# A hybrid decoder layer with product-key experts: no gathered rows beside the gate tables, the last tables stored in three parts, and a new order of loads in the dense stretch

## The chip, the cores and the metric

One NeuronCore of a Trainium2 chip runs the whole layer in one launch. The time is the device time of that core in microseconds (us), lower is better. The engines are TensorE (PE, with its weight loads as PEld), VectorE (DVE), ScalarE (ACT), GpSimd (POOL) and SyncE (SP), which only issues transfers; 16 DMA engines move the data for all of them.

## What is computed

The reference, cut to what matters (1024 tokens, width 1024, 8 heads, 128 keys, 16384 experts):

```python
h = h + mixers(rmsnorm(h)) @ w_out                  # pooling and short convolution
xf = rmsnorm(h)
q = (xf @ w_query).reshape(T, 8, 2, 128)
s = einsum('thpc,hpkc->thpk', q, sub_keys)          # 128 scores for each half
s1, i1 = top_k(s[:, :, 0], 16); s2, i2 = top_k(s[:, :, 1], 16)
top_s, pos = top_k(all_pair_sums(s1, s2), 16)       # 16 experts for each head
gates = softmax(top_s)                              # 128 experts for a token
act = gelu(einsum('tkd,td->tk', expert_u[idx], xf))
h = h + einsum('tk,tkd->td', gates * act, expert_v[idx])
out = rmsnorm(h, norm_final_g)
```

## The kernel before

Tokens lie in 8 tiles of 128. Four of the tiles (512 tokens) are *dense*: TensorE computes all 16384 experts for them, and a table of gates, zero for most experts, picks out what counts. The other four are *gathered*: GpSimd fetches the 128 rows of expert_u and then of expert_v for every token with one indirect DMA for each k (128 rows of 4 KB, 0.52 MB), and VectorE does the dot product (L1176) or the weighted sum (L1187). One such fetch with its VectorE instruction is called a *row* below; there are 1024. They pass through a ring of 8 buffers (`ring`), and POOL (L669) waits until VectorE has used the row 8 before.

The stages:

1. *Mixing* (to about 655 us): projections, mixers, queries and scores, in the hand-written order `steps`. VectorE ranks the scores beside it and takes the first 64 rows. Towards its end POOL also scatters the gates of one dense tile into the tables in HBM (L640).
2. *Tables* (about 655 to 831 us): the tables of the other three dense tiles, in 48 batches of 8 tokens. A batch b needs two sets of one-hot matrices: the first is made by VectorE for even b (L1453) and by ScalarE for odd b (L975, L977), the second always by VectorE (L1457, 8 instructions). TensorE multiplies them (L788), ScalarE copies the product to SBUF (L999), and every fourth batch SP stores 2 MB of tables to `gate_tables` (L568). After batches 5, 13, 21, 29, 37 and 45 TensorE also computes one *score tile* (L775: the scores of 128 experts for 512 tokens), and ScalarE applies gelu (L983). VectorE may be 3 batches ahead of TensorE. After every third batch VectorE runs `fill("hots", b)`: what `take(HOT_FILL)` handed out, which is one row each, 16 in all.
3. *Score tiles 6 to 9*, then the *dense stretch* (about 859 to 2579 us): 16 groups g. In a group TensorE first makes 8 sums (`piece`, L821, 16 matmul instructions each, 6.87 us), which multiply the 8 gated tiles of the group by 8 blocks of expert_v, and then 8 score tiles (6.87 us each), the tiles 8(g+1)+2 to 8(g+1)+9. I call these two parts the *sum half* and the *tile half* of a group. VectorE multiplies every score tile by its gates (L1242) and adds every sum to `sums` (L1248).
4. The tail: final norms and stores, 11 us after the last sum.

What orders the work. VectorE runs one list, `order`, made at build time: ranking units of the last two gathered tiles, rows and dense items (`gate`, `sum`) are interleaved in proportion to their planned costs, so a dense item comes after some 4 rows. The first list entries are 3 rows beside each ranking unit, then gates 0 to 7 in one run. TensorE's first sum of a group waits for the gates of all 8 tiles of that group (`w_ready`), the last of which is the sixth tile of the tile half before it, so VectorE may be about two score tiles late. SP runs its transfers strictly in order, each with a wait for its buffer: `load_u(x)` (4 slots of 0.5 MB), `load_v(g, j)` (8 slots of 0.5 MB, all free after the last sum of the group before), `load_gates(h)` (1 MB, 2 slots, each for 4 score tiles; waits until the tiles of table h-2 are gated). Before the change SP loads, in a tile half: v 0 to 2 at once, after each score tile the u tile 4 further and one v, and the two gate tables at the third and the seventh tile: 8 u, 8 v and 2 gate tables, 10 MB. In a sum half it loads nothing. At the end of the tables SP stores the last 2 MB in two parts, loads v 0 to 2, gate table 0, v 3 to 7, gate table 1, the four h tiles (L593), u 10 to 13, and gate table 2.

Of the kernel before, what the change touches and what calls it, by code (L numbers as in the profile page):

```python
# [22 lines left out]
HEADS, KEYS, TOPK = 8, 128, 16  # L23
# [33 lines left out]
STAGES = 2  # L57
# [4 lines left out]
GJ = 4  # L62
HALF_GROUPS = KEYS // GJ
VJ = 8
GROUPS = KEYS // VJ
SUMS = 2 * DENSE_TILES
USLOTS = 4
# [3 lines left out]
EARLY = GSLOTS  # L71
# [5 lines left out]

FILL = [[(f"conv{g}", 4.0) for g in range(4)] + [("gate", gate), ("y", y), ("y2", y2), ("outp", outp), ("query", query)]
        for gate, y, y2, outp, query in ((0.0, 0.0, 0.0, 0.0, 0.0), (4.0, 13.0, 6.0, 10.0, 70.0), (4.0, 13.0, 6.0, 10.0, 70.0), (0.0, 10.0, 3.0, 0.0, 66.0))]
HOT_FILL = 1.0  # L80
DENSE_SPEED = 1.0
FIRST_FILL = 42.0
KEYS_ROWS = 3
# [2 lines left out]
def program(nc, hT, x_rows, w_all, sub_keys, pool_w, small, rows_g, expert_u, expert_v, uT, out):  # L86
# [45 lines left out]
    dense = [("tile", x, 0) for x in range(VJ + 2)]  # L132
# [11 lines left out]
    with ctx:  # L144
# [3 lines left out]
        def sem(name):  # L148
            return ctx.enter_context(nc.semaphore(name))
# [151 lines left out]
        table_out = sem("table_out")  # L301
        table_kept = [sem(f"table_kept{i}") for i in range(STAGES)]
        first_kept = sem("first_kept")
        xfT_in = sem("xfT_in")
        u_in = [sem(f"u_in{i}") for i in range(USLOTS)]
        v_in = [sem(f"v_in{i}") for i in range(VJ)]
        g_in = [sem(f"g_in{i}") for i in range(2)]
        s_full = sem("s_full")
        act_ready = sem("act_ready")
        w_ready = sem("w_ready")  # L310
        o_full = sem("o_full")
# [5 lines left out]
        def full(step):  # L317
            return position[step] + 1
# [12 lines left out]
        def of_tile(d, t):  # L331
            return d[t, :, :]
# [25 lines left out]
        def take(us):  # L358
            nonlocal rows, since_digits
            got, spent = [], 0.0  # L360
            since_digits += 100.0
            while spent < us:
                row_ready = rows < 2 * HK and list(GATHERED_RANK)[rows // HK] in ranked
                if to_rank and not (to_rank[0][0] == "pick" and since_digits < PLACES_US):
                    unit = to_rank.pop(0)
                elif row_ready:
                    unit = ("row", 0, 0)
                else:
                    break
                if unit[0] == "row":  # L370
                    unit = ("row", rows, 0)
                    rows += 1
                since_digits = 0.0 if unit[0] == "digits" else since_digits + COST[unit[0]]
                if unit[0] == "keep":
                    ranked.add(unit[1])
                got.append(unit)
                spent += COST[unit[0]]
            return got
# [34 lines left out]
        for b in range(BATCHES):  # L413
            plan["hots", b] = take(HOT_FILL) if b % 3 == 2 else []

# [58 lines left out]
        x, early = 0, [t for t in range(2) if first_row["u", t] + HK <= rows]  # L474
        for kind, a, b in order:
            if kind == "gate":
                x = a
# [22 lines left out]
        @block.sync  # L500
        def _(sp):
            def load_x(n):

                if n >= 2:
                    sp.wait_ge(pe_step, full(("query", n - 2, 3)))
                    if DENSE_OF[n - 2]:
                        sp.wait_ge(xfT_kept[n - 2], 16 * len(DENSE_OF[n - 2]))
                sp.dma_start(xnT[n % 2][:, :, 0:GW], hT[:, :, BASE[n] + META:BASE[n] + COLS]).then_inc(xT_loaded[n], 16)

            loads = [0]  # L510

            def load_w():
                k = loads[0]
                loads[0] += 1
                if k >= WSLOTS:
                    _, by, count = uses[k - WSLOTS]
                    sp.wait_ge(pe_step if by == "step" else w_freed, count)
                sp.dma_start(wslot[k % WSLOTS].rearrange("p k n -> p (k n)"), w_all[uses[k][0], :, :]).then_inc(w_loaded[k % WSLOTS], 16)

            for s in range(2):  # L520
                sp.dma_start(xnT[0][:, s * NG:(s + 1) * NG, :], hT[:, s * NG:(s + 1) * NG, BASE[0]:BASE[0] + COLS]).then_inc(x_first[s], 16)
            sp.dma_start(smalls[:], small).then_inc(small_in, 16)
            load_w()
            load_w()
            load_x(1)
            sp.dma_start(poolw.rearrange("p g n -> p (g n)"), pool_w).then_inc(const_in, 16)
            sp.dma_start(skT, sub_keys).then_inc(const_in, 16)
            sp.dma_start(g_ffn, rows_g[:, 0:D]).then_inc(const_in, 16)
            for n in range(GRPS):
                for i in range(20 if n + 1 < GRPS else 18):  # L530
                    load_w()
                    if i == 0 and 2 <= n + 1 < GRPS:
                        load_x(n + 1)


            sp.wait_ge(pe_step, LAST_STEP)
            for n in range(GRPS):
                if DENSE_OF[n]:
                    sp.wait_ge(xfT_kept[n], 16 * len(DENSE_OF[n]))
            sp.dma_start(xfT, xfT_d).then_inc(xfT_in, 16)  # L540

            def load_u(x):
                if x >= USLOTS:
                    sp.wait_ge(s_full, x - USLOTS + 1)
                sp.dma_start(uslot[:, x % USLOTS, :], uT[x, :, :]).then_inc(u_in[x % USLOTS], 16)

            def load_v(g, j):
                if g > 0:
                    sp.wait_ge(o_full, g * SUMS)
                x = g * VJ + j  # L550
                sp.dma_start(vrows[:, j, :], v_rows[:, x * D:(x + 1) * D]).then_inc(v_in[j], 16)

            def load_gates(h):
                if h >= 2:
                    sp.wait_ge(w_ready, GJ * (h - 2) + GJ)
                sp.dma_start(gtab[h % 2].rearrange("p c j t -> p c (j t)"), g_d[h, :, :, :]).then_inc(g_in[h % 2], 16)

            for x in range(USLOTS):
                load_u(x)
            next_u = USLOTS  # L560
            for c in range(TABLE_CHUNKS):
                while next_u - USLOTS < BETWEEN and AFTER_BATCH[next_u - USLOTS] < (c + 1) * (CHUNK // HOTS):
                    load_u(next_u)
                    next_u += 1
                sp.wait_ge(table_out, (c + 1) * (CHUNK // 4))
                to, of = g_d[:, :, FIRST_CHUNK + c, :].rearrange("g p n -> p g n"), tables[:, c % STAGES].rearrange("p (g j) t -> p g (j t)", j=GJ)
                if c < TABLE_CHUNKS - 1:
                    sp.dma_start(to, of).then_inc(table_kept[c % STAGES], 16)  # L568
                else:

                    sp.dma_start(to[:, 0:2], of[:, 0:2]).then_inc(first_kept, 16)
                    sp.dma_start(to[:, 2:], of[:, 2:]).then_inc(table_kept[c % STAGES], 16)

            sp.wait_ge(table_full, 2 * BATCHES)
            for j in range(3):
                load_v(0, j)

            def stage_kept(c):
                sp.wait_ge(table_kept[c], 16 * ((TABLE_CHUNKS - 1 - c) // STAGES + 1))

            last_stage = (TABLE_CHUNKS - 1) % STAGES
            assert last_stage == STAGES - 1
            for c in range(last_stage):
                stage_kept(c)
            sp.wait_ge(first_kept, 16)
            sp.wait_ge(scattered, 16 * HK)
            load_gates(0)
            for j in range(3, VJ):
                load_v(0, j)
            stage_kept(last_stage)  # L590
            load_gates(1)
            for t in range(DENSE_TILES):
                sp.dma_start(sums[:, t, :], of_tile(h2_d, DENSE_TILE[t])).then_inc(d_h2_in, 16)  # L593

            while next_u < EARLY + USLOTS:
                load_u(next_u)
                next_u += 1


            pending = []  # L600
            for kind, a, b in dense:
                if kind == "tile":
                    if EARLY <= a < KEYS - USLOTS:
                        load_u(a + USLOTS)
                    if pending:
                        load_v(*pending.pop(0))
                    if a % GJ == 0 and 0 < a and a // GJ + 1 < HALF_GROUPS:
                        load_gates(a // GJ + 1)
                elif b == SUMS - 1 and a + 1 < GROUPS:
                    for j in range(3):  # L610
                        load_v(a + 1, j)
                    pending = [(a + 1, j) for j in range(3, VJ)]

            for t in range(DENSE_TILES):
                sp.wait_ge(d_out, t + 1)
                sp.dma_start(of_tile(out, DENSE_TILE[t]), sums[:, t, :]).then_inc(out_kept, 16)
# [891 lines left out]
```

## Time and profile before

| | |
|---|---|
| time, median of 3 runs | 2581.6 us (2580.3 to 2588.5) |
| the profiled execution | 2591.22 us, its span 2589.5 us |
| PE / DVE / POOL / ACT busy | 96% / 76% / 55% / 16% of the span |
| moved by the DMA engines | 857.67 MB, mean 331 GB/s |

The profiled execution took 9.6 us more than the median, and 1.7 us of it lie outside its span. Busy shares are averages over stages that are bound by different things; what matters here is which wait ends last in the tables and in the dense stretch.

### The profile page before, as it was taken

The numbers are of one execution on the slowest core, as the hardware profiler recorded it, in microseconds if no ns is written. First come the engines' busy times: TensorE is split into PE (matmuls) and PEld (weight loads), VectorE is DVE, ScalarE is ACT, GpSimd is POOL, SyncE is SP. The second block draws the span as 40 slices with busy tenths as digits, with TensorE's granted clock in tenths as the row PEclk, the third lists the DMA queues.
The fourth block names the chain that finished last, engine by engine and source line by source line (L and its number), as shares of the span: only waits on it lengthen the run. The fifth ranks groups of instructions, "written<-read, shape, count | busy, mean of one in ns | idle before, by whom it ended". The sixth has DMA issues, their size and how long they took to land.

```text
span 2589.5 us, 23985 instructions
## 1 busy us (share of the span) xinstructions
PE 2483.6 (96%) x7561; PEld 1365.6 (53%) x7561; DVE 1974.0 (76%) x4252; ACT 424.3 (16%) x783; POOL 1436.0 (55%) x1169
## 2 busy tenths in 40 slices
PE   8999989999788899999999999999999999999998
PEld 7687776867666344444444444444444444444443
DVE  4318879777799778677887867779787777878788
ACT  0113313232787000010011000000000000000001
POOL 0000486678611267656665757667575776766664
PEclk9999999999999999999999999999999999999999
DMA  8544886955788889979999999999999999999997
GB/s 333 215 164 148 337 264 173 376 151 131 223 234 243 332 335 363 414 258 419 375 388 392 359 415 347 394 393 410 401 386 407 369 383 412 402 407 404 419 396 276
DMA packets 288062, 857.67 MB, mean 331 GB/s; under 512 B 42048, under 2 KB 99392, under 8 KB 273344
## 3 DMA queue, kind: packets, MB, share of 16 engines
q0 software_dynamic: 167184, 541.73, 55.4%
q1 hardware_dynamic: 108400, 289.25, 29.6%
q10 hardware_dynamic: 12352, 25.17, 2.6%
q8 instruction: 60, 0.98, 0.1%
q14 instruction: 66, 0.54, 0.1%
HBM read 807.75 MB, written 48.30 MB: 331 GB/s over the span
## 4 chain that ended last, share of the span: by engine, by line
PE 30%; POOL 22%; DMA 21%; issue 12%; DVE 10%; ACT 3%; DVEq 1%; SPq 0%; ACTq 0%; another core or an unknown queue 0%
POOL ring L669 17%; DMA ring<-in_expert_u,idx 11%; PE pairs L689 9%; DMA ring<-in_expert_v,idx 9%; PE pairs L821 8%; PE pairs L775 8%; POOL gate_tables L640 5%; DVE arena L1187 2%; PE pairs L707 1%; DVE junk L1176 1%; PE pairs L732 1%; ACT arena L975 1%; PE pairs L788 1%; ACT pick_all L854 1%; DMA arena<-gate_tables 1%
## 5 line engine op out<-in xcount | busy, mean ns | idle before, releaser
L669 POOL DMA_INDIRECT ring<-in_expert_u,idx x512 | 647.0, 1264 | 641.3 <-DVE dots L1176 385.5
L821 PE MATMUL pairs<-arena 128*128 128x512 f32 x2048 | 889.5, 596 | 21.5 <-DVE arena L1242 20.4
L775 PE MATMUL pairs<-arena 128*128 128x512 f32 x2048 | 882.9, 592 | 0.1
L1176 DVE CUSTOM_DVE_ANT_0 junk<-ring,xf 128x1024 bf16<-128x1024 f32 x512 | 614.3, 1223 | 200.6 <-DMA ring<-in_expert_u,idx 189.3
L669 POOL DMA_INDIRECT ring<-in_expert_v,idx x512 | 571.5, 1116 | 307.1 <-DVE arena L1187 145.5
L821 PEld LDWEIGHTS pairs<-arena 128*128 128x128 f32 x2048 | 390.7, 191 | 517.8 <-issue 513.8
L775 PEld LDWEIGHTS pairs<-arena 128*128 128x128 f32 x2048 | 388.5, 190 | 487.0 <-issue 487.0
L1187 DVE SCALAR_TENSOR_TENSOR arena<-ring,arena 128x1024 f32<-128x1024 f32 x381 | 474.1, 1282 | 107.0 <-DMA ring<-in_expert_v,idx 105.0
L689 PE MATMUL pairs<-arena 128*128 128x256 f32 (+1 forms) x1792 | 395.5, 383 | 5.3 <-ACT arena L936 4.1
L689 PEld LDWEIGHTS pairs<-arena 128*128 128x128 f32 x1792 | 342.9, 192 | 56.1 <-ACT arena L936 4.9
L983 ACT ACTIVATE arena<-pairs 128x512 f32<-128x512 f32 x128 | 75.9, 596 | 1155.0 <-PE pairs L775 978.9
L640 POOL DMA_INDIRECT gate_tables<-gate,place x128 | 210.8, 1647 | 56.7 <-issue 38.9
L1187 DVE SCALAR_TENSOR_TENSOR xf<-ring,arena,xf 128x1024 f32<-128x1024 f32 x126 | 155.4, 1281 | 17.9 <-DMA ring<-in_expert_v,idx 17.6
L788 PE MATMUL pairs<-arena 128*128 128x128 f32 x768 | 95.0, 283 | 33.8 <-ACT arena L999 21.0
L732 PE MATMUL pairs<-arena 128*128 128x512 f32 x256 | 113.7, 602 | 5.1 <-DVE arena L1367 5.1
L788 PEld LDWEIGHTS pairs<-arena 128*128 128x128 f32 x768 | 91.1, 197 | 40.6 <-DVE arena L1457 20.2
L1242 DVE TENSOR_TENSOR arena<-arena 128x512 f32<-128x512 f32 x128 | 87.3, 686 | 30.2 <-ACT arena L983 15.7
L1457 DVE TENSOR_SCALAR arena<-iota,arena 128x128 f32<-128x128 f32 x384 | 101.6, 346 | 8.2 <-PE pairs L788 8.2
L1248 DVE TENSOR_TENSOR arena<-arena,pairs 128x512 f32<-128x512 f32 x128 | 87.0, 680 | 22.2 <-remote 13.3
L854 ACT ACTIVATE pick_all<-digit,place 128x256 bf16<-128x256 f32 x128 | 80.5, 723 | 44.5 <-DVE digit L1120 34.1
L732 PEld LDWEIGHTS pairs<-arena 128*128 128x128 f32 x256 | 49.4, 194 | 64.6 <-issue 55.9
L1052 DVE MAX8 tops<-arena 128x8 f32<-128x128 f32 x112 | 24.4, 280 | 67.9 <-ACT arena L951 66.7
(174 smaller groups left out, 1070.3 us busy)
## 6 DMA issues: line engine op xcount, KB each, us to landing
arena<-in_w_all SPq DMA_DIRECT2D x80, 1024.0 KB
arena<-in_uT SPq DMA_DIRECT2D x128, 512.0 KB
arena<-in_expert_v SPq DMA_DIRECT2D x128, 512.0 KB
arena<-gate_tables SPq DMA_DIRECT2D x32, 1024.0 KB, 7.8
gate_tables<-arena SPq DMA_DIRECT2D x11, 2048.0 KB
gate_tables<-junk ACTq DMA_DIRECT2D x4, 2048.0 KB, 15.1
ring<-in_expert_u,idx POOLq DMA_INDIRECT x512
ring<-in_expert_v,idx POOLq DMA_INDIRECT x512
```

Of the source, the lines that this page charges most:

```text
L640: nc.gpsimd.indirect_dma_start(out=g_flat, out_offset=bass.IndirectOffsetOnAxis(ap=place[:, k:k + 1], axis=0), in_=gate[:, k:k + 1], in_of ...
L669: nc.gpsimd.indirect_dma_start(out=ring[:, r % RING, :], out_offset=None, in_=expert_u if table == "u" else expert_v, in_offset=bass.Indir ...
L689: last = nc.tensor.matmul(out_, w[:, k, c * P:(c + 1) * P], xn[:, k, :], start=(k == 0), stop=(k == KD - 1))
L732: last = nc.tensor.matmul(pair[:, q * 512:(q + 1) * 512], yT[:, NG * (1 - half) + k, t * P:(t + 1) * P], w_out[q].rearrange("p k n -> p (k ...
L775: last = nc.tensor.matmul(score_bank[x], uslot[:, x % USLOTS, k * P:(k + 1) * P], xfT[:, k, :], start=(k == 0), stop=(k == KD - 1))
L788: last = nc.tensor.matmul(g_bank[(2 * b + m) % 4][:, q * KEYS:(q + 1) * KEYS], hots[:, c, 0, 4 * m + q, :], hots[:, c, 1, 4 * m + q, :], s ...
L821: last = nc.tensor.matmul(o_bank[n % 4], gated[:, x % GSLOTS, t * P:(t + 1) * P], vrows[:, j, half * 512:(half + 1) * 512], start=(j == 0) ...
L854: last = nc.scalar.activation(pick_hot[:, a], digit[:].rearrange("p h s k -> p k (h s)"), ACT.Square, scale=32.0, bias=place16[:, a:a + 1])
L1176: nc.vector.tensor_tensor_reduce(out=junk[:, r % 2, :], in0=row, in1=xf[:, t % 2, :], scale=1.0, scalar=0.0, op0=ALU.mult, op1=ALU.add, ac ...
L1187: nc.vector.scalar_tensor_tensor(out=to[:, k % 2, :], in0=row, scalar=weight[:, k:k + 1], in1=h2 if k == 0 else to[:, k % 2, :], op0=ALU.m ...
L1242: nc.vector.tensor_tensor(s, s, gtab[a // GJ % 2][:, :, a % GJ, :], ALU.mult).then_inc(w_ready, 1)
L1457: last = nc.vector.tensor_scalar(hots[:, c, 1, t, :], iota[:], routeT[:, 1, k:k + 1], routeT[:, 2, k:k + 1], ALU.is_equal, ALU.mult)
```

## The change

Four edits. `HOT_FILL` goes from 1.0 to 0.0, so `take` hands out no rows in the tables, and the 16 rows come later in `order` (there are then 960 rows after the tables, not 944). The store of the last chunk of tables is cut into three parts (gate tables 0 and 1, 2 to 15, 16 to 31), with a semaphore `next_kept` for the second part, and `load_gates(1)` waits for the first two parts alone; the wait for the third (`stage_kept`) now stands behind it. `load_gates(2)` is issued directly behind the h tiles, and u 10 to 13 no longer come before the groups. In the groups SP's order is new: in the sum half it loads the first four u tiles of the coming tile half, after sums 1, 2, 4 and 5, and one gate table after sum 2 (3 MB); in the tile half v 0 and 1 at once, then the other four u tiles, v 2 to 7 after the first five tiles, and one gate table after the third (7 MB).

```diff
-HOT_FILL = 1.0
+HOT_FILL = 0.0
@@ stores of the tables, c == TABLE_CHUNKS - 1 @@
                     sp.dma_start(to[:, 0:2], of[:, 0:2]).then_inc(first_kept, 16)
-                    sp.dma_start(to[:, 2:], of[:, 2:]).then_inc(table_kept[c % STAGES], 16)
+                    sp.dma_start(to[:, 2:HALF_GROUPS // 2], of[:, 2:HALF_GROUPS // 2]).then_inc(next_kept, 16)
+                    sp.dma_start(to[:, HALF_GROUPS // 2:], of[:, HALF_GROUPS // 2:]).then_inc(table_kept[c % STAGES], 16)
@@ before the groups @@
             for j in range(3, VJ):
                 load_v(0, j)
+            sp.wait_ge(next_kept, 16)
+            load_gates(1)
             stage_kept(last_stage)
-            load_gates(1)
             for t in range(DENSE_TILES):
                 sp.dma_start(sums[:, t, :], of_tile(h2_d, DENSE_TILE[t])).then_inc(d_h2_in, 16)
-            while next_u < EARLY + USLOTS:
-                load_u(next_u)
-                next_u += 1
-            pending = []
-            for kind, a, b in dense:
-                if kind == "tile":
-                    if EARLY <= a < KEYS - USLOTS:
-                        load_u(a + USLOTS)
-                    if pending:
-                        load_v(*pending.pop(0))
-                    if a % GJ == 0 and 0 < a and a // GJ + 1 < HALF_GROUPS:
-                        load_gates(a // GJ + 1)
-                elif b == SUMS - 1 and a + 1 < GROUPS:
-                    for j in range(3):
-                        load_v(a + 1, j)
-                    pending = [(a + 1, j) for j in range(3, VJ)]
+            assert next_u == EARLY
+            load_gates(2)
+            for g in range(GROUPS):
+                tiles = list(range(VJ * (g + 1) + 2, min(VJ * (g + 2) + 2, KEYS)))
+                for x, sums_done in zip(tiles, (1, 2, 4, 5)):
+                    sp.wait_ge(o_full, SUMS * g + sums_done)
+                    load_u(x)
+                    if sums_done == 2:
+                        load_gates(2 * g + 3)
+                if g + 1 < GROUPS:
+                    load_v(g + 1, 0)
+                    load_v(g + 1, 1)
+                for i, x in enumerate(tiles[:USLOTS + 1]):
+                    if x + USLOTS in tiles:
+                        load_u(x + USLOTS)
+                    sp.wait_ge(s_full, x + 1)
+                    load_v(g + 1, 2 + i)
+                    if i == USLOTS:
+                        load_v(g + 1, 3 + i)
+                    if i == 2 and 2 * g + 4 < HALF_GROUPS:
+                        load_gates(2 * g + 4)
```

## Rows read from the trace of the kernel before

**Rows 1.** The page: busy time of the engines, then slices of PE and DMA.
```profile
PE 2483.6 (96%) x7561; PEld 1365.6 (53%) x7561; DVE 1974.0 (76%) x4252; ACT 424.3 (16%) x783; POOL 1436.0 (55%) x1169
...
PE   8999989999788899999999999999999999999998
```
**Rows 2.** Busy time by stretch: PE, PEld, DVE, ACT, POOL; granted clock, DMA share, GB/s.
```profile
670.00:700.00 30.00, 20.59 (x108) 15.94 (x107) 17.73 (x54) 19.09 (x43) 19.18 (x16) 0.83 0.93 299
700.00:830.00 130.00, 108.41 (x710) 86.44 (x709) 121.43 (x388) 109.84 (x257) 17.23 (x14) 1.00 0.81 234
...
872.00:2579.00 1707.00, 1693.11 (x3928) 747.45 (x3926) 1347.93 (x1932) 113.01 (x184) 1100.76 (x934) 1.00 0.97 381
```
**Rows 3.** Timeline of PE in the tables: start, duration, line, count, [idle before <-releaser].
```profile
679.00 7.03 PE L775 MATMUL pairs<-arena 128*128 128x512 f32 x16
693.21 10.61 PE L788 MATMUL pairs<-arena 128*128 128x128 f32 x64 [7.18 <-DVE arena L1457]
...
715.03 7.03 PE L775 MATMUL pairs<-arena 128*128 128x512 f32 x16
...
741.47 7.03 PE L775 MATMUL pairs<-arena 128*128 128x512 f32 x16
748.34 5.52 PE L788 MATMUL pairs<-arena 128*128 128x128 f32 x48
```
**Rows 4.** Timelines of DVE and then of POOL, 672 to 690 us.
```profile
672.06 4.25 DVE L1457 TENSOR_SCALAR arena<-iota,arena 128x128 f32<-128x128 f32 x16
688.58 1.22 DVE L1176 CUSTOM_DVE_ANT_0 junk<-ring,xf 128x1024 bf16<-128x1024 f32 x1 [12.27 <-DMA ring<-in_expert_u,idx]
...
679.45 1.56 POOL L640 DMA_INDIRECT gate_tables<-gate,place  x1 [0.30 <-issue]
681.32 1.00 POOL L669 DMA_INDIRECT ring<-in_expert_u,idx  x1 [0.30 <-issue]
```
**Rows 5.** Chain that ended last, one period of the tables: start, duration, what.
```profile
741.63 6.87 PE pairs L775 x16
...
756.41 2.32 ACT arena L975 x8
```
**Rows 6.** Timeline of SP's transfers behind the tables, then DVE's first gates.
```profile
846.58 0.33 SPq L556 DMA_DIRECT2D arena<-gate_tables  x1
846.95 9.23 SPq L593 DMA_DIRECT2D arena<-h_scratch  x4
856.22 9.96 SPq L545 DMA_DIRECT2D arena<-in_uT  x4
866.22 6.90 SPq L556 DMA_DIRECT2D arena<-gate_tables  x2
...
870.27 2.50 DVE L1242 TENSOR_TENSOR arena<-arena 128x512 f32<-128x512 f32 x4 [9.56 <-DMA arena<-gate_tables]
```
**Rows 7.** Timeline of PE in the dense stretch.
```profile
871.11 33.91 PE L821 MATMUL pairs<-arena 128*128 128x512 f32 x72 [7.84 <-DVE arena L1242]
...
1650.96 49.16 PE L821 MATMUL pairs<-arena 128*128 128x512 f32 x114 [1.64 <-DVE arena L1242]
...
2211.57 50.72 PE L821 MATMUL pairs<-arena 128*128 128x512 f32 x114 [4.04 <-DVE arena L1242]
```
**Rows 8.** Waits, 872 to 2580 us: us in total, times, longest.
```profile
PE pairs L821 <- DVE arena L1242: 19.6, 6, 7.8
PE pairs L821 <- DVE arena L1248: 1.1, 2, 1.0
```
**Rows 9.** Busy time by stretch, columns as in rows 2: a tile half, a sum half.
```profile
1500.00:1550.00 50.00, 50.00 (x117) 22.04 (x117) 34.25 (x58) 2.99 (x5) 31.15 (x24) 1.00 1.02 417
1550.00:1600.00 50.00, 50.00 (x118) 22.23 (x117) 38.77 (x65) 0.60 (x1) 40.85 (x31) 1.00 0.91 322
```
**Rows 10.** Timeline of DVE in a tile half.
```profile
2164.29 1.28 DVE L1187 SCALAR_TENSOR_TENSOR arena<-ring,arena 128x1024 f32<-128x1024 f32 x1 [1.21 <-DMA ring<-in_expert_v,idx]
...
2210.74 0.69 DVE L1242 TENSOR_TENSOR arena<-arena 128x512 f32<-128x512 f32 x1
```

More of the change, by code:

```diff
@@ L303, in program @@
         first_kept = sem("first_kept")
+        next_kept = sem("next_kept")
         xfT_in = sem("xfT_in")
```

## The prediction, made before the changed kernel was run

> **What bounds the kernel now.** I read the page first. PE is busy 96% of the span, and its slices show 9 nearly everywhere, with a dip in slices 11 to 14 [rows 1]; one slice is 65 us, so the dip is the table stage. That says where PE time can still be won: in the tables, and in short stops elsewhere. Second, busy time by stretch: from 872 to 2579 us PE is busy 1693.1 of 1707 us, DVE 1347.9, POOL 1100.8, and the DMA engines are at 0.97 with 381 GB/s [rows 2]. So the dense stretch is PE's, with the DMA engines nearly full beside it. In the tables no engine is full: from 700 to 830 us DVE is busy 121 of 130 us, ACT 110, PE 108 [rows 2]. Third, for that stage, PE's timeline against the chain that ended last. The score tiles of the tables start at 679.00, 715.03 and 741.47 us [rows 3], and then every 26.4 us: the first period lasted 36.03 us, the others 26.44. In the ordinary periods the chain runs over PE's score tile and batches and over ACT's one-hot matrices and copies [rows 5]; DVE is in none of its pieces there, though it is the busiest engine. In the first period PE stood still for 7.18 us on DVE's matrices of L1457 and then ran 64 small matmuls in 10.61 us, where 48 take 5.52 us in an ordinary period [rows 3]; the granted clock of that stretch is 0.83 on average [rows 2], that is, partly the lower of the two levels. DVE was late there because of one row: its instruction of L1176 waited 12.27 us for a fetch that POOL could issue only at 681.32 us, behind its last scatter at 679.45 [rows 4].
>
> **The change, part by part.**
>
> *No rows in the tables.* 16 rows leave DVE's stream there. In the ordinary periods that takes 2 or 3 rows of 1.2 us from DVE, which is not on the chain [rows 5], so I count nothing. In the first period it takes away the 12.27 us stop. What is late next? DVE's matrices for batches 4 and 5 are done at 676.3 us [rows 4], those of 6 and 7 would follow by 682 us (two times 2.1 us and one L1453 of 1.2), and PE's score tile ends at 686.0 [rows 3]. So PE no longer waits for DVE and goes on as in an ordinary period, with ACT and PE as the bound. Gain: 36.03 - 26.44 = 9.6 us. Bounds: 10.4, if both the stop of 7.18 us and the slow matmuls (10.61 us for 64, where 7.36 would do) are saved in full; 5 if the first 2 MB store of tables, which then has only some 15 us to land before ACT writes that buffer again, arrives late, since it shares the DMA engines with 9 fetches at that point (0.93 busy, 299 GB/s [rows 2]). I take 9.6.
>
> *The last tables in three parts.* SP issued the load of gate table 1 at 846.58 us, right behind the v loads, and it came to DVE at 870.27 us, after a wait of 9.56 us [rows 6]; PE lost 7.84 us to it and the next 72 matmuls took 33.91 us, where 114 elsewhere take 49.16, so 2.9 us went to a lower clock [rows 7]. The wait that the new semaphore shortens was under 0.5 us of those 24: the load is late because of the megabytes queued ahead of it on SP's queue, and these stay. Gain 0 to 0.4 from the wait; up to 2.5 since DVE, free of its last rows, starts its ranking earlier relative to PE (an estimate: up to 5 us, since it may be three batches ahead and no longer spends time on rows), and so up to 2 fetches of 0.52 MB leave the window before 870 us, at 420 GB/s. Cost up to 0.5 for one more store. I take 0.7. The stop of 7.84 us stays.
>
> *Gate table 2 before u 10 to 13.* It was issued at 866.22 us behind four u loads that took 9.96 us to issue [rows 6]; now it goes out some 6 us earlier. PE did not wait there, so nothing by itself; it gives DVE a better start. The u tiles then wait for sums 1 to 5, and they are needed 48 us after the first of these: hidden.
>
> *16 more rows in the dense stretch.* 960 rows instead of 944, about one more for each half of a group. For DVE that is 16 x 1.2 = 20 us of 359 us idle [rows 2]. For the DMA engines it is 8.4 MB, 22 us at the stretch's mean of 381 GB/s. These lie beside PE's work if DVE is not too late with gates and sums, which is the question.
>
> *The new order of loads.* DVE is already late at times: PE waited 19.6 + 1.1 us for it from 872 to 2580 us, in 8 places [rows 8]; without the first (7.84) that is 12.9 us in 7 places, the largest before the sixth gate of groups whose rows had come late, as at 1650.96 and 2211.57 [rows 7]. After the longer of these the matmuls ran slower for a while: 50.72 against 49.16 us for 114 [rows 7], about 3.6 us in all at two places. So 16.5 us of PE's time in the dense stretch hang on DVE's lateness, and that hangs on rows: in a tile half DVE waits 1.21 us for each row of 1.28 us, so a row takes 2.5 us instead of 1.3, and the gate that PE needs comes at 2210.74 us [rows 10]. The tile half around 1500 to 1550 has the DMA engines at 1.02 and 417 GB/s, the sum half after it at 0.91 and 322 GB/s, with POOL issuing back to back (31 fetches of 1.32 us and their 0.3 us gaps fill 50 us) [rows 9]. A half lasts 54.9 us, so at 420 GB/s it can carry 23.1 MB. Before: tile half 10 MB of loads, 13.1 left, 25 rows, while 31 are planned; sum half 34 rows by POOL's rate. Together 59 for 62.6 planned. After: tile half 7 MB, 16.1 left, 30.7 rows; sum half still 34 rows by POOL, which with 3 MB is 20.8 MB and fits. Together 64 to 65 for 64 planned. So the lateness should stop growing even with the added rows. Waits left: 0 to 16.5 us of the same kind; I take 2 in the profiled execution, so a gain of 14.5.
>
> Sum for the profiled execution: 9.6 + 0.7 + 14.5 = 24.8, so 2591.2 becomes 2566.4. The median of the runs was 9.6 us lower than that execution, and PE's stops in the dense stretch are the likeliest thing to be shorter in it: only their 16.5 us, and nothing else that I found, can vary with how fetches fall. I therefore take 8 of the 14.5 for the median, between 2 and 14.5: 9.6 + 0.7 + 8 = 18.3, and 2581.6 becomes 2563.3.
>
> One rule of the Trainium skill speaks against the change. "DMA: Bandwidth & Descriptors", section Specifications, gives a limit of about 358 GB/s from HBM for one core. By it the dense stretch would already be above what the memory can give, there would be no spare share in the sum halves, and the 8.4 MB of added rows would cost an estimated 23 us. The trace disagrees: 381 GB/s over 1707 us and 417 over a tile half.
>
> **The rivals.**
>
> *A, the forecast:* 2563, with a range of its own from 2556 (all of the sum) to 2569 (2 of the dense 14.5).
>
> *B, dense stops unchanged:* the loads moved into the sum half delay rows there by as much as they free in the tile half, since both need the same engines, and the added rows just use up the rest. For it: the bytes are the same. Against: 322 GB/s in the sum half. Then only the tables count: 2581.6 - 10.3 = 2571.3.
>
> *C, half given back:* as B, but each of the two late stretches of u rows grows by its added rows. Four of the stops lie there; 2 rows more in each of 4 groups at about 2 us a row are 16 us of lateness, of which the v rows' slack takes half. 2581.6 - 10.3 + 8 = 2579.
>
> *D, the DMA engines are the bound (slower):* all of the 8.4 MB is paid at 381 GB/s, 22.0 us, less 10.3: 2593.3. It decides once the sum halves have no room beyond the 3 MB: then lateness passes the two score tiles (13.7 us) in every group and PE stops in each. For it: 0.97 busy over the whole stretch [rows 2]. Against: the stops are 12.9 us in 7 places, for 16 groups [rows 8]; a bound resource would stop PE in every group.
>
> *E, the change does not do what it says in the tables:* another thing is late right behind DVE in the first period (the store's landing, above), and the gain there is 5 or less; with unchanged dense stops 2576.
>
> **How the numbers follow.** Chances: A 0.62, B 0.14, C 0.10, D 0.07, E 0.07. The likeliest is A, 2563. A measurement of this kernel can tell about 0.3% from no change, which is 7.7 us, so faster means under 2573.9 and slower over 2589.3. Faster: A, B and a bit of E, 0.78. Same: C, the rest of E and the near end of D, 0.15. Slower: D, 0.07. The range for 8 in 10 leaves out D and the far ends of A and C: 2553 to 2578.
>
> **What would show it.** In the changed kernel's trace: score tiles of the tables 26.4 us apart from the first on, with no DVE wait for a ring row; PE's stop near 860 us still 6 to 8 us long, for gate table 1; waits of PE for L1242 and L1248 behind it below 5 us in total, and sum halves above 350 GB/s. B is right if these waits stay near 13 us, C if they pass 20, D if PE stops in nearly every group. Wrong would be: a stop of PE for a u or v load, which came later than before; ACT waiting for a table store in the first period; or a dense stretch that starts 9 us earlier and ends as late as before.

## The result, and the profile after

| | before | after |
|---|---|---|
| median | 2582.1 us (2580.3 to 2588.5, 4 runs) | 2559.4 us (2558.4 to 2563.6, 4 runs) |
| profiled execution | 2591.2 us, span 2589.5 | 2559.9 us, span 2558.1 |
| ratio of the runs | | 0.991 (0.989 to 0.993) |

The change takes 22.7 us, 0.9%, off the median; 2563 was forecast, with 2553 to 2578 as the range. The kernel before was timed again beside each set of experiments below, with medians of 2580.0, 2581.0 and 2580.1 us, and each experiment is compared with the one of its own set.

The line numbers of the changed kernel are 10 higher: L798, L785, L831, L1252, L1258, L1467 there are L788, L775, L821, L1242, L1248, L1457 before. PE's timeline in the tables, changed kernel, answers to [rows 3] (columns: start, duration, line, count, [idle before <-releaser]):

```profile
678.21 7.03 PE L785 MATMUL pairs<-arena 128*128 128x512 f32 x16
685.08 5.52 PE L798 MATMUL pairs<-arena 128*128 128x128 f32 x48
...
704.65 7.03 PE L785 MATMUL pairs<-arena 128*128 128x512 f32 x16
...
731.10 7.03 PE L785 MATMUL pairs<-arena 128*128 128x512 f32 x16
```

The first period is 704.65 - 678.21 = 26.44 us, like the second; it was 36.03. There is no DVE wait in it, and the small matmuls behind the score tile run at their usual 5.52 us for 48. On DVE the 12.27 us wait of [rows 4] is gone, and DVE now waits for PE instead:

```profile
680.75 2.14 DVE L1467 TENSOR_SCALAR arena<-iota,arena 128x128 f32<-128x128 f32 x8
687.06 2.14 DVE L1467 TENSOR_SCALAR arena<-iota,arena 128x128 f32<-128x128 f32 x8 [4.17 <-PE pairs L798]
```

PE's timeline in the dense stretch, changed kernel, answers to [rows 7]:

```profile
849.25 3.67 PE L831 MATMUL pairs<-arena 128*128 128x512 f32 x8 [0.73 <-issue]
859.23 53.34 PE L831 MATMUL pairs<-arena 128*128 128x512 f32 x120 [6.31 <-DVE arena L1252]
912.40 55.10 PE L785 MATMUL pairs<-arena 128*128 128x512 f32 x128
...
2491.73 55.10 PE L831 MATMUL pairs<-arena 128*128 128x512 f32 x128
```

Every line between those is one of 54.93 us from start to start, but for the last tile half, which has six tiles and takes 41.2 us. None has a wait: from 912.40 us to the end of the last sum PE does not stop once. The waits view says the same of PE (us in total, times, longest), where [rows 8] had 19.6 in 6 and 1.1 in 2:

```profile
PE pairs L831 <- DVE arena L1252: 6.3, 1, 6.3
```

So the profiled execution's 31.4 us go as follows, by the starts in the two timelines: 0.8 before the tables' first score tile (nothing that the change touches lies there: over the profiled executions of all fourteen kernels this tile starts anywhere from 673.5 to 681.1 us), 9.6 in the first period, 3.2 in the first sum half (66.3 us from its first matmul to the first score tile before, 63.2 after), 17.8 in the rest of the dense stretch (1597.2 us from there to the last sum half, now 1579.3).

### The profile page after: what moved, and what is told of

Its sections match the earlier page's. It is cut to its first block, busy times and chain, and to the rows that moved or that the text cites. A ratio compares the mean times of both kernels' runs of the same rounds, so it can differ in the third digit from the quotient of the medians.

```text
span 2558.1 us, 24120 instructions
## 1 busy us (share of the span) xinstructions
PE 2474.3 (97%) x7561; PEld 1360.4 (53%) x7561; DVE 1971.3 (77%) x4252; ACT 424.1 (17%) x782; POOL 1452.8 (57%) x1169
## 4 chain that ended last, share of the span: by engine, by line
PE 85%; DVE 6%; ACT 4%; DMA 1%; issue 1%; DVEq 1%; POOL 1%; SPq 1%; ACTq 0%
PE pairs L831 34%; PE pairs L785 33%; PE pairs L699 12%; ACT arena L985 2%; PE pairs L742 1%; PE pairs L717 1%; PE pairs L798 1%; ACT arena L1009 1%; DMA arena<-gate_tables 1%; PE pairs L769 1%; ACT pick_all L864 1%; POOL ring L679 1%; DVE topi L1073 0%; DVE topi L1065 0%; ACT arena L987 0%
## 5 line engine op out<-in xcount | busy, mean ns | idle before, releaser
L679 POOL DMA_INDIRECT ring<-in_expert_u,idx x512 | 660.7, 1290 | 610.7 <-DVE dots L1186 343.5
L831 PE MATMUL pairs<-arena 128*128 128x512 f32 x2048 | 883.4, 593 | 7.0 <-DVE arena L1252 6.3
L785 PE MATMUL pairs<-arena 128*128 128x512 f32 x2048 | 882.5, 592 | 0.0
L831 PEld LDWEIGHTS pairs<-arena 128*128 128x128 f32 x2048 | 389.6, 190 | 498.4 <-issue 497.5
L785 PEld LDWEIGHTS pairs<-arena 128*128 128x128 f32 x2048 | 388.6, 190 | 486.5 <-issue 486.5
L1252 DVE TENSOR_TENSOR arena<-arena 128x512 f32<-128x512 f32 x128 | 87.6, 688 | 61.2 <-ACT arena L993 48.9
L1258 DVE TENSOR_TENSOR arena<-arena,pairs 128x512 f32<-128x512 f32 x128 | 87.5, 684 | 51.6 <-PE pairs L831 50.9
L1467 DVE TENSOR_SCALAR arena<-iota,arena 128x128 f32<-128x128 f32 x384 | 101.3, 347 | 25.5 <-PE pairs L798 25.5
L798 PE MATMUL pairs<-arena 128*128 128x128 f32 x768 | 91.4, 277 | 28.1 <-ACT arena L1009 25.3
L798 PEld LDWEIGHTS pairs<-arena 128*128 128x128 f32 x768 | 88.2, 192 | 34.0 <-issue 30.9
## 6 DMA issues: line engine op xcount, KB each, us to landing
arena<-gate_tables SPq DMA_DIRECT2D x32, 1024.0 KB, 11.3
```

The source lines that it names most:

```text
L679: nc.gpsimd.indirect_dma_start(out=ring[:, r % RING, :], out_offset=None, in_=expert_u if table == "u" else expert_v, in_offset=bass.Indir ...
L785: last = nc.tensor.matmul(score_bank[x], uslot[:, x % USLOTS, k * P:(k + 1) * P], xfT[:, k, :], start=(k == 0), stop=(k == KD - 1))
L798: last = nc.tensor.matmul(g_bank[(2 * b + m) % 4][:, q * KEYS:(q + 1) * KEYS], hots[:, c, 0, 4 * m + q, :], hots[:, c, 1, 4 * m + q, :], s ...
L831: last = nc.tensor.matmul(o_bank[n % 4], gated[:, x % GSLOTS, t * P:(t + 1) * P], vrows[:, j, half * 512:(half + 1) * 512], start=(j == 0) ...
L1252: nc.vector.tensor_tensor(s, s, gtab[a // GJ % 2][:, :, a % GJ, :], ALU.mult).then_inc(w_ready, 1)
L1467: last = nc.vector.tensor_scalar(hots[:, c, 1, t, :], iota[:], routeT[:, 1, k:k + 1], routeT[:, 2, k:k + 1], ALU.is_equal, ALU.mult)
```

## The experiments

All were timed beside the kernel before. *Stops* are PE's waits behind the first 6 to 8 matmuls of the dense stretch, read from the one profiled execution of each kernel. The first is the wait for gate table 1 (in e12, where that is in time, it is one for a v load); the later ones are added up. The column "to before" compares medians of many executions, so a stop column and a median need not move together. In the fences the lines of the experiments' kernels lie up to four lines from those of the kernel they were made from (L831 and L835, L785 and L786).

| run | what it has | median | to before | first stop | later stops |
|---|---|---|---|---|---|
| before | | 2580 to 2582 | | 7.8 | 12.9 |
| after | all | 2559.4 | -22.7 | 6.3 | 0 |
| e1 | rows out, old order | 2584.8 | +4.8 | 6.5 | 17.1 |
| e9 | 8 rows out, old order | 2580.3 | +0.2 | 8.2 | 11.4 |
| e3 | 1 row out, old order | 2571.0 | -9.0 | 7.5 | 7.1 |
| e2 | new order, rows in the tables | 2570.7 | -9.4 | 7.7 | 0 |
| e6 | new order, 14 rows in the tables | 2562.1 | -18.9 | 8.7 | 0 |
| e5 | after, two-part store | 2559.9 | -21.2 | 7.1 | 0 |
| e7 | after, gate table back | 2560.6 | -20.4 | 6.6 | 0 |
| e10 | after, u tiles back | 2573.0 | -7.1 | 6.2 | 9.8 |
| e8 | after, 15.7 MB more | 2570.5 | -10.5 | 6.8 | 7.0 |
| e4 | after, gate table 1 earlier | 2557.6 | -22.4 | 1.2 | 2.2 |
| e11 | e4, every fourth odd batch by DVE | 2550.4 | -29.7 | 1.7 | 3.4 |
| e12 | e4, every second odd batch by DVE | 2551.4 | -28.7 | 1.1 | 3.1 |

### The two parts alone

**e1, only the rows.** `HOT_FILL = 0.0` in the kernel before.

> The kernel before with no rows in the tables, and SP's old order and two-part store. My theory (the two gains are separate: 9.6 us from one stop in the first period of the tables, the rest from the order of loads in the dense stretch): the first period of the tables falls from 36.0 to 26.4 us; in the dense stretch PE's stops behind the first one stay or grow (12.9 us before, 13 to 25 now, since 16 rows more meet the old order), so 2566 to 2576 us. Rival 1 (the rows out of the tables are all of the change, DVE starts the dense stretch less late and that ends the stops too): 2558 to 2562 us with stops under 3 us. Rival 2 (each added row is paid in the dense stretch, 22 us): 2590 or more.

Measured 2584.8 us (2575.6 to 2593.2, 12 runs), ratio 1.002 (1.000 to 1.004). The small matmuls behind the first two score tiles start at 680.41 and 706.85 us, 26.44 us apart, so the tables' 9.6 us are there, and in the median they are all given back and more. Its profiled execution shows the kind of loss but not its whole size. It took 2577.1 us, 7.7 less than the median, and its later stops are 17.1 us against 12.9. It is still 14.1 us below the profiled kernel before, since the first period gave 9.6 and the tables began 5.5 earlier, which is the scatter named above. Two of its stops:

```profile
1107.45 29.14 PE L821 MATMUL pairs<-arena 128*128 128x512 f32 x64 [5.51 <-DVE arena L1248]
...
2082.83 50.86 PE L821 MATMUL pairs<-arena 128*128 128x512 f32 x114 [2.80 <-DVE arena L1242]
```

Both rivals fall, and my own range was too low by 9 us. That the stops of a typical execution grow by more than I allowed is the likely reason; no profiled execution shows it. Rival 2, full payment, was the nearer one: against e3 below, 15 more moved rows cost 13.8 us.

**e2, only the order of loads and the three-part store.** `HOT_FILL = 1.0` in the changed kernel.

> The changed kernel with its 16 rows back in the tables: SP's new order and the three-part store alone. My theory: the first period stays at 36.0 us; PE's stops in the dense stretch behind the first one are gone (0 to 2 us against 12.9), so 2567 to 2573 us, and with e1 the two parts add up to the change within 4 us. Rival 1 (the order of loads moves nothing, the bytes are the same): 2579 to 2583 us with stops of 10 us or more. Rival 3 (the two parts need each other): the gain here and in e1 together is under 15 of the 22.7 us.

Measured 2570.7 us (2568.5 to 2573.8). The stop of the first period is back, and no later one is left:

```profile
690.83 8.37 PE L798 MATMUL pairs<-arena 128*128 128x128 f32 x48 [7.15 <-DVE arena L1467]
...
868.62 54.47 PE L831 MATMUL pairs<-arena 128*128 128x512 f32 x120 [7.74 <-DVE arena L1252]
922.92 55.10 PE L785 MATMUL pairs<-arena 128*128 128x512 f32 x128
```

So the order of loads ends the stops by itself. But e1 and e2 together give -9.4 + 4.8 = -4.6 us where the change gives -22.7: rival 3 holds, against what I expected. The two parts need each other: the rows' 9.6 us are kept only if the dense stretch can take the rows, and with the new order it can.

### Which rows

**e3, one row.** `take(HOT_FILL) if b % 3 == 2 and b != 5 else []` in the kernel before.

> The kernel before with one row fewer in the tables, the one after batch 5, whose fetch POOL can issue only behind its scatters; the other 15 stay. My theory (that single row is the table stage's whole gain): the first period is 26.4 to 27.5 us, and the table stage ends as early as in e1 within 1 us, so 2568 to 2576 us. Rival (the stage is bound by DVE, and all 16 rows count, 16 x 1.2 = 19 us spread over it): the first period falls by little or the stop moves to the next row at batch 8 (some 8 us of it), and the stage is at most 2 us shorter.

Measured 2571.0 us, -9.0. One row of the sixteen is the table stage's gain to within 0.5 us; its score tiles start at 675.55 and 701.99 us, 26.44 apart (the next period is 26.93, the rest 26.44):

```profile
675.55 7.03 PE L775 MATMUL pairs<-arena 128*128 128x512 f32 x16
...
701.99 7.03 PE L775 MATMUL pairs<-arena 128*128 128x512 f32 x16
```

**e9, half of the rows.** `... and b >= 24` in the kernel before.

> The kernel before (old order of loads, two-part store) with half of the 16 rows left in the tables, those from batch 26 on; 8 are moved to the dense stretch. A dose between the two runs with the old order: with 1 row moved the median was 9.0 us below the kernel before, with 16 it was 4.8 above. My theory (under the old order each added row in the dense stretch costs some 14/15 us, for it makes VectorE later in halves that already overflow): 2 to 3 us below the kernel before, 2575 to 2580 us. Rival (the loss in the run with 16 came from where single ranking units or norms fell in the list, not from the number of rows): 2568 to 2573 us, like the one with 1 row, or 2583 and more, like the one with 16.

Measured 2580.3 us, +0.2. With the old order the median goes -9.0, +0.2, +4.8 us for 1, 8 and 16 rows moved: against the one moved row, 9.2 us for 7 more and 4.6 for the next 8, so 0.6 to 1.3 us for each, 0.9 in the mean. It rises with the number, as my theory said, but not evenly, and the median lies just above my range of 2575 to 2580. The rival, that where single units fell in the list decides and not the number of rows, wanted a value like that of one end; this one lies between them.

**e6, 14 rows back in the tables, new order.** The changed kernel with `take(1.0) if b % 3 == 2 and b >= 8`.

> The changed kernel with 14 of the 16 rows back in the tables, from batch 8 on, so that only the two of batches 2 and 5 are moved. My theory (with the new order of loads the added rows of the dense stretch cost nothing, and rows in the later periods of the tables cost nothing either): 2558 to 2563 us, no stops behind the first one in either. Rival (the dense stretch still pays for added rows a little, less than under the old order): 2552 to 2556 us.

Measured 2562.1 us (2560.6 to 2564.4), 2.7 above the changed kernel. Under the new order the added rows cost nothing in the dense stretch: behind the first stop there is none in either. What the 14 rows cost may lie in the stop for gate table 1, 8.74 us against 6.31, with periods of 26.44 us in both. That is not shown: in e2, with all 16 rows in the tables, this stop is 7.74 us, and in e5, e7, e8 and e10, with none there, it is 7.10, 6.62, 6.79 and 6.16.

### Which loads

**e7, only the u tiles moved.** In the changed kernel, `load_gates(2 * g + 3)` goes from behind sum 2 to the end of the tile half before (and `load_gates(3)` ahead of the groups).

> The changed kernel with the gate table of the sum half loaded at the end of the tile half again, so only the four u tiles stay moved: tile half 8 MB, sum half 2 MB. My theory (what counts is how many MB leave the tile half, and 2 of the 3 do): stops behind the first one are 0 to 4 us, 2559 to 2565 us. Rival (SP stood in the wait of that gate table for VectorE's late gates, with u loads queued behind it, and that was the trouble): stops of 8 us or more and 2568 us or more, with PE waiting for u loads in it.

Measured 2560.6 us, no stop. SP did stand in the wait for the gates again, 207.3 us in 17 waits, much as before (204.6 us in 26), and it did no harm.

```profile
SPq L557 <- DVE arena L1253: 207.3, 17, 20.9
```

**e10, only the gate table moved.**

```diff
+            for x in range(EARLY, EARLY + USLOTS):
+                load_u(x)
             load_gates(2)
...
                 for x, sums_done in zip(tiles, (1, 2, 4, 5)):
                     sp.wait_ge(o_full, SUMS * g + sums_done)
-                    load_u(x)
...
+                for x in tiles[USLOTS:]:
+                    if x + USLOTS < KEYS:
+                        load_u(x + USLOTS)
```

> The changed kernel with its four u tiles of the sum half loaded at the end of the tile half again; only the gate table stays in the sum half: tile half 9 MB, sum half 1 MB. The complement of the run in which only the u tiles were moved, which had no stops and 2560.6 us. My theory (what counts is the MB taken out of the tile half, 1 of 3 here): stops of 4 to 15 us behind the first one, 2564 to 2576 us. Rival (any smoothing will do, or the early gate table 2 is what counts): 2558 to 2562 us and no stops.

Measured 2573.0 us (2569.0 to 2582.1), with stops of 1.42, 2.02, 1.40 and 4.98 us:

```profile
2195.29 51.24 PE L835 MATMUL pairs<-arena 128*128 128x512 f32 x114 [4.98 <-DVE arena L1256]
```

By what leaves the tile half in the code: 0 MB 2584.8 us (e1), 1 MB 2573.0, 2 MB 2560.6, 3 MB 2559.4, all with 16 rows moved. The third MB is worth nothing that can be told. Between e1 and e10 the three-part store changes too (worth nothing by e5), and so does the order inside the tile half: two v loads at once and not three, and the last u tiles behind all v loads. In e10 u 10 to 13 still go ahead of gate table 2, as before the change. So the 12 us of that step are not the gate table's alone.

The code's MB are also not what the tile halves carried. In the kernel before, SP waits for VectorE's gates at the second gate table, and that table and the u tile behind it often went out in the sum half, as here, where the sum half begins at 1533.29 us:

```profile
1535.09 0.33 SPq L556 DMA_DIRECT2D arena<-gate_tables  x1
1535.46 0.43 SPq L545 DMA_DIRECT2D arena<-in_uT  x1
```

So "in a sum half it loads nothing" holds for the code and not for the trace. Over the 14 whole tile halves of eight tiles, SP issued 9.2 MB in each in e1, 8.9 in e10, 8.3 in e7 and 7.3 in the changed kernel (a 0.5 MB load counted as 0.524, a gate table as 1.05). The order is that of the medians, but 0.3 MB go with the first 12 us, 0.6 with the second and 1.0 with the last 1. What follows the medians better is how long VectorE waits for rows in a tile half: 17.0, 15.8, 11.3 and 10.5 us in the mean.

**e8, more bytes.** In the changed kernel, behind the load after sum 4: `sp.dma_start(spare_d[g, :, :, :], uT[2 * g:2 * g + 2, :, :]).then_inc(spared, 16)`, a copy into a tensor that nothing reads.

> The changed kernel with a copy of 1 MB that nobody needs in each of 15 sum halves, after the fifth sum, HBM to HBM: 15.7 MB, nearly twice what the 16 rows move. It shows how much room the DMA engines have left in the sum halves. My theory (room for 1 to 2 MB beyond the 3 of the loads and the rows): stops grow to 0 to 10 us, 2559 to 2570 us. Rival 2 (the DMA engines are the bound of the dense stretch): each byte is paid, 15.7 MB at 390 GB/s, 40 us, 2590 or more.

Measured 2570.5 us, 11.2 above the changed kernel for 15.7 MB, 28% of the 40 us of a bound resource, and half a microsecond above my range. So the DMA engines are not the bound. The stops come back, 7.0 us in all, but only from 2000 us on: most of the 15 sum halves took the extra 1 MB without one, and the later ones had less room than that.

### The stop that was left, and a version that beats both

**e5, the store in two parts.**

> The changed kernel with the last tables stored in two parts again and gate table 1 waiting for both, as before; the rest of the change stays. My theory (gate table 1 is late by what is queued ahead of it, so the third part is worth 0 to 1 us): PE's stop before the ninth matmul of the dense stretch is 6 to 8 us, 2558 to 2562 us. Rival (the three parts are a large piece of the gain): the stop is over 10 us and the time 2565 or more.

Measured 2559.9 us with a first stop of 7.10 us. The third part and its semaphore are worth nothing that can be told.

**e4, gate table 1 ahead of v 3 to 7.**

```diff
+            sp.wait_ge(next_kept, 16)
+            load_gates(1)
             for j in range(3, VJ):
                 load_v(0, j)
-            sp.wait_ge(next_kept, 16)
-            load_gates(1)
```

> The changed kernel with gate table 1 loaded ahead of v 3 to 7, to test why PE still stops 6.3 us before the ninth matmul of the dense stretch. My theory (the load is late by the 2.5 MB queued ahead of it on SP's queue, not by the store it waits for): it lands some 4 to 6 us earlier, PE's stop there falls from 6.3 to under 3 us, with up to 1.7 us of slow matmuls behind it; 2552 to 2556 us. Rival (the store decides, since the load now has to wait for it on SP with the v loads behind it): the stop stays at 5 to 8 us or moves to a wait for v, 2559 us or more.

Measured 2557.6 us (2554.5 to 2562.6), 1.8 below the changed kernel. The 6.31 us stop is 1.17 us:

```profile
850.50 1.13 PE L831 MATMUL pairs<-arena 128*128 128x512 f32 x2 [1.17 <-DVE arena L1252]
851.80 3.67 PE L831 MATMUL pairs<-arena 128*128 128x512 f32 x6 [0.17 <-DMA arena<-in_expert_v]
```

The load was late by what was queued ahead of it, as argued. The median falls by less than the stop does and lies 1.6 us above my range; 2.2 us of small stops come in its place. Against the kernel before in its own set it is 22.4 us faster, and the changed kernel was 22.7, so the 1.8 us are not settled.

**e11 and e12, VectorE takes one-hot sets from ScalarE.** Both start from e4. `BY_DVE` holds the odd batches 11, 19, 27, 35 and 43 (e12: 7, 11, 15 and so on). The edit is cut here; TensorE's wait for ScalarE's set goes for the same batches.

```diff
-                if b % 2 == 0:
+                if b % 2 == 0 or b in BY_DVE:
                     nc.vector.tensor_tensor(hots[:, c, 0], iota[:].unsqueeze(1)...
...
-                if b % 2 == 1 and b + 2 < BATCHES:
+                if b % 2 == 1 and b + 2 < BATCHES and b + 2 not in BY_DVE:
                     first_hots(b + 2)
```

> A version meant to beat both: the changed kernel with gate table 1 ahead of v 3 to 7, and in the tables VectorE, which has no rows left there, makes the first one-hot set of every fourth odd batch (11, 19, 27, 35, 43) in place of ScalarE: 1.2 us there for 3.6 us here. My theory (the periods of the tables are ScalarE's and TensorE's): these five periods go from 26.4 to about 23.2 us, 15 us less in all, 2540 to 2546 us. Rival (the 2 MB stores of tables, two for each period, are next): 24.5 us or more for a period, with ScalarE waiting for the store, 2548 us or more.

> As the run before it, but VectorE makes the first set of every second odd batch (7, 11, 15, and so on, 11 of them). TensorE needs at least 8 x 1.8 + 6.87 = 21.3 us for a period, VectorE 8 x 2.05 + 6 x 1.15 = 23.3. My theory: a period of 22.5 to 23.5 us, now VectorE's, so 0 to 5 us less than with every fourth, 2538 to 2545 us. Rival (the stores are the bound already): the same time as with every fourth, within 2 us.

Measured 2550.4 and 2551.4 us, ratios 0.989 (0.987 to 0.990) and 0.988 (0.986 to 0.990), 9.0 and 8.0 us below the changed kernel and 7.2 and 6.2 below e4; the two can't be told apart. Both lie above my ranges, for the periods are 24.55 us in both, not 23.2:

```profile
676.35 7.03 PE L786 MATMUL pairs<-arena 128*128 128x512 f32 x16
...
689.97 5.85 PE L799 MATMUL pairs<-arena 128*128 128x128 f32 x48 [1.24 <-ACT arena L1010]
696.96 4.11 PE L799 MATMUL pairs<-arena 128*128 128x128 f32 x32 [1.13 <-DVE arena L1468]
700.90 7.03 PE L786 MATMUL pairs<-arena 128*128 128x512 f32 x16
```

That confirms that ScalarE's 3.6 us were on the path, and that a fourth of the odd batches is enough. The rival's stores are not the next bound (ScalarE waited 4.2 us for them, twice in all, in e11). In each of these periods PE waits 1.24 us for ScalarE's copies and 1.13 us for DVE's matrices, and DVE waits for PE's batches in the same ones (4.1 us in the first, 2.4 in the second in e11). That fits the three buffers of one-hot matrices, but no run changes their number, so this is argued and not shown. e11 is the fastest kernel of the study by its median.

## Why the prediction was right

*Tables: right in mechanism and size.* 9.6 us forecast and 9.6 in the trace; e3 shows that the one row behind the scatters is all but 0.5 of it. That the other rows are off the chain of the tables' periods holds too: they are 26.44 us in e6 with 14 rows in them.

*Gate table 1: right in mechanism, too small in size.* 0.7 us were put down, 0 to 2.5 as bounds for the fetches that leave the window. The trace has 3.2 (1.5 of the stop, 1.4 from less slow matmuls behind it). The term was taken near its low end without a row for it. How much of the 3.2 is the change stays open: e5, which differs only in the store, has a stop of 7.10 us and 54.47 us of matmuls behind it where the changed kernel has 6.31 and 53.34. The three parts as such are worth nothing, as forecast (e5).

*Gate table 2, and u 10 to 13 later:* PE waits for no u tile in the changed kernel. Right as far as that goes; not tried alone.

*The new order: right in direction and nearly in size, but the count of fetches behind it was off.* The forecast had 25 + 34 = 59 fetches for two halves before and 30.7 + 34, so 64 to 65, after, for 64 planned. The stretches by busy time (PE, PEld, DVE, ACT, POOL with its fetches, clock, DMA share, GB/s), a tile half and a sum half, the kernel before first:

```profile
1478.40:1533.30 54.90, 54.90 (x130) 24.29 (x129) 32.98 (x55) 5.46 (x8) 29.50 (x26) 1.00 1.01 405
1533.30:1588.20 54.90, 54.90 (x129) 24.31 (x128) 45.77 (x77) 0.60 (x1) 45.35 (x32) 1.00 0.93 340
```

and the changed one:

```profile
1461.80:1516.70 54.90, 54.90 (x130) 24.29 (x129) 40.36 (x67) 5.46 (x8) 36.71 (x28) 1.00 1.02 406
1516.70:1571.60 54.90, 54.90 (x130) 24.29 (x129) 46.00 (x79) 0.60 (x1) 44.03 (x35) 1.00 0.98 381
```

26 + 32 = 58 fetches became 28 + 35 = 63, near the forecast. But this sum half, with 340 GB/s, is one of the emptiest of the kernel before. The same counts, what SP issued and how long DVE waited for rows, over every whole half behind the first sum half (14 tile halves, 13 sum halves; a fetch counts where it starts), are in the mean:

| | tile half, before | after | sum half, before | after |
|---|---|---|---|---|
| fetches | 27.7 | 29.0 | 33.5 | 33.4 |
| GB/s | 410 | 410 | 364 | 384 |
| MB issued by SP | 9.3 | 7.3 | 1.25 | 3.1 |
| DVE waits for rows, us | 15.4 | 10.5 | 5.4 | 4.4 |

So the tile half gained 1.3 fetches, not 5.7, and the whole group went from 61.2 to 62.4. The forecast took the 10 MB of the code as loaded in the tile half, where 9.3 were issued (and its MB are 1.05 each beside fetches of 0.52, which alone is one fetch), and read 1.21 us of wait for every row off one place, where the mean is half a microsecond. What holds is the rest: the sum halves took the loads without losing a fetch, and DVE waits less where the gates are due. In the whole dense stretch it waited 290 us for rows before, and 205 after, with 16 rows more. The waits views (us in total, times, longest), before and after:

```profile
DVE junk L1176 <- DMA ring<-in_expert_u,idx: 167.1, 167, 2.8
DVE arena L1187 <- DMA ring<-in_expert_v,idx: 105.0, 106, 2.6
...
DVE xf L1187 <- DMA ring<-in_expert_v,idx: 17.6, 17, 2.3
```

```profile
DVE junk L1186 <- DMA ring<-in_expert_u,idx: 133.9, 124, 3.0
...
DVE arena L1197 <- DMA ring<-in_expert_v,idx: 62.5, 66, 2.3
...
DVE xf L1197 <- DMA ring<-in_expert_v,idx: 8.8, 9, 2.1
```

*The sizes.* 14.5 us of the dense stretch were forecast for the profiled execution and 17.8 came. For the median I took 8; the 22.7 measured less 9.6 and about 3 leave 10. That the dense term of the median came near is in part luck: the 8 was a choice between 2 and 14.5. The guess behind it, that only the stops can make the profiled execution slower than the median, is not shown. For it: the runs spread over 14 us in the kernel before (22 runs) and 18 in e1 (12), which have stops, and over 5 us in e2 (8) and 4 in e6 (6), which have none. Against: e8 has 7.0 us of stops and 4.7 us of spread (6 runs), and the start of the tables moves by up to 7.6 us between profiled executions.

*The rivals.* Rival B (the moved loads delay as much as they free) falls with e2. The mechanism of C (the added rows eat the gain) is real, but under the old order alone: e1 is it. I had put its price at 8 us; by e1 against e3 it is 13.8. D (the DMA engines are the bound) falls with e8. E falls with the first period of 26.44 us; ScalarE waited 1.3 us once for a table store there, at 704.42 us, with no effect on the period. The limit of 358 GB/s that "DMA: Bandwidth & Descriptors", Specifications, in the Trainium skill gives is passed further by the changed kernel: 390 GB/s from 860 to 2548 us.

*What I missed* is that the two parts hang together: the sum has a term for each and none for both. It came out right because both were there. Alone, the rows' term of 9.6 would have had the wrong sign: e1 is 4.8 us slower than the kernel before.

## What to carry to other kernels

Where a transfer stream and a compute stream share the DMA engines and both repeat with a period, count the bytes of each part of the period against what the engines can move in it, and move loads from the part that overflows to the one with room; the mean over the stage (0.97 here) doesn't show it. Count them in the trace, over all periods: the code's list and one period both misled here. One instruction in an in-order engine's list that waits for a late transfer can be a stage's whole loss, so look for that one before taking out its fifteen sisters. And test two edits alone and together: here one of them alone made the kernel slower by 4.8 us (95% interval of the ratio 1.000 to 1.004), and with the other it is worth 11.3 (e2 against after; 13.3 by their differences to the kernel before).

## What the runs showed of the hardware

An overfull tile half may cost repeatability as well as time: 14 and 18 us of spread with stops, 5 and 4 without, in kernels that differ in the order of the loads, the store and the place of the rows. It is not shown as a rule, since e8 has stops and a spread of 4.7 us and the numbers of runs differ. And 15.7 MB of copies in HBM cost 11 us, 28% of the 40 us that they would take at 390 GB/s, when placed where the engines moved 384 GB/s. One transfer can be 24 us from issue to use by what is queued ahead of it: with 2.5 MB of v loads put behind gate table 1, PE's stop for it went from 6.3 to 1.2 us (e4).
